# A two-layer trunk on one core: router and end in smaller pieces, heads in pairs

## The edit

The table of steps runs heads 0 to 7 in pairs, as heads 8 to 15 were. In the router, the four halves of `x` times gain are made by VectorE, in four places, in place of two whole products by GpSimd; GpSimd fetches the gain at an earlier signal, and clears the buffers of expert outputs, which VectorE did. The transposes of the second half of `x` stand between the router's first two parts, and two clock-keeping matmuls take the place of six. The last expert's last down tile goes bank by bank, so that each bank is copied as it ends. The final norm multiplies by the gain in halves, in another order. In every feed-forward, the last group's hidden values are split one half tile earlier in the order of ScalarE and VectorE.

```diff
-STEPS = {1: [("forget", 0)], 3: [("turn_forget", 0)], 5: [("bias", 0), ("turn", 0)], 6: [("scores", 0)], 7: [("scores", 1)],
-         8: [("probs", 0), ("scores", 2)], 9: [("probs", 1), ("scores", 3), ("values", 0)],
-         10: [("probs", 2), ("values", 1)], 11: [("probs", 3), ("values", 2)], 12: [("values", 3)],
-         13: [("turn", 1)], 14: [("scores", 4)], 15: [("scores", 5), ("probs", 4)],
-         16: [("scores", 6), ("probs", 5), ("values", 4)], 17: [("scores", 7), ("probs", 6), ("values", 5)],
-         18: [("turn", 2), ("probs", 7), ("values", 6)], 19: [("scores", 8), ("scores", 9), ("values", 7)],
+STEPS = {1: [("forget", 0)], 3: [("turn_forget", 0)], 5: [("bias", 0), ("turn", 0)],
+         6: [("scores", 0), ("scores", 1)],
+         8: [("probs", 0), ("probs", 1), ("scores", 2), ("scores", 3)], 9: [("values", 0), ("values", 1)],
+         10: [("probs", 2), ("probs", 3)], 11: [("values", 2), ("values", 3)],
+         13: [("turn", 1)], 14: [("scores", 4), ("scores", 5)],
+         16: [("probs", 4), ("probs", 5), ("scores", 6), ("scores", 7)], 17: [("values", 4), ("values", 5)],
+         18: [("turn", 2), ("probs", 6), ("probs", 7)],
+         19: [("scores", 8), ("scores", 9), ("values", 6), ("values", 7)],
          20: [("probs", 8), ("probs", 9), ("scores", 10), ("scores", 11)],
          21: [("turn", 3), ("probs", 10), ("probs", 11)], 22: [("scores", 12), ("scores", 13)],
          23: [("probs", 12), ("probs", 13), ("scores", 14), ("scores", 15)]}
...
         tile_in = [sem(f"tile_in{i}") for i in range(RAW_SLOTS)]
         hi_done, cut_done, half_used = sem("hi_done"), sem("cut_done"), sem("half_used")
         x_ready, h_ready = sem("x_ready"), sem("h_ready")
+        y_bank_done = sem("y_bank_done")
         down_done, square_by_act, counts_done = sem("down_done"), sem("square_by_act"), sem("counts_done")
         head_scaled = sem("head_scaled")
         unit_done, unit_added = sem("unit_done"), sem("unit_added")
...
         silu_before_cut = {2 * (up_tile(g) + 2) + CUT_SLOTS - 1: g for g in range(NG)}
         mult_before_cut = {2 * (up_tile(g) + 4) + CUT_SLOTS - 1: g for g in range(NG)}
-        hid_before_cut = {2 * (up_tile(g + 1) + 1 if g + 1 < NG else down_tile(g) - 1) + CUT_SLOTS: g
+        hid_before_cut = {2 * (up_tile(g + 1) + 1 if g + 1 < NG else down_tile(g) - 1) + CUT_SLOTS - (g + 1 == NG): g
                           for g in range(NG)}
         def per_trip(trip, step):
...
         def moe_trip(pass_no, e):
             return e + NE * pass_no
+        def clear_expert_outputs(eng):
+            eng.memset(spread[:, :].bitcast(F32), 0.0).then_inc(spread_ready, 1)
+            for half in range(2):
+                cols = slice(half * 512, (half + 1) * 512)
+                eng.memset(y_hi[:, cols].bitcast(F32), 0.0).then_inc(y_hi_done, 1)
+                eng.memset(y_lo[:, cols].bitcast(F32), 0.0).then_inc(y_done, 1)
         block = ctx.enter_context(nc.Block())
...
                         pool.wait_ge(proj_by_dve, 6 * layer + beta + 1)
                         rotate(pool, link, b, 1, rope_by_pool)
-            pool.wait_ge(rstd_ready, 9)
+            pool.wait_ge(var_ready, 9)
             pool.dma_start(gain[:, :], a["l1_norm_ffn"].partition_broadcast(P)).then_inc(gain_in, 16)
-            pool.wait_ge(gain_in, 16)
-            pool.wait_ge(unit_added, 24)
-            for t in range(TT):
-                pool.tensor_tensor(h[:, t, :], x[:, t, :], gain[:, :], ALU.mult).then_inc(h_ready, 1)
-            pool.wait_ge(h_ready, TT)
+            pool.wait_ge(hT_done, 4 * 4 + 4)
+            clear_expert_outputs(pool)
+            pool.wait_ge(h_ready, 2 * TT)
             pool.dma_start(gain[:, :], a["final_norm"].partition_broadcast(P)).then_inc(gain_in, 16)
...
             root(9, rstd_x)
             cut_hi(act, 2 * FFN0[1] + 4)
             act.wait_ge(rstd_ready, 10)
-            act.wait_ge(h_ready, TT)
-            for cols in (slice(0, WIDE), slice(WIDE, D)):
+            for half, cols in enumerate((slice(0, WIDE), slice(WIDE, D))):
                 for t in range(TT):
+                    act.wait_ge(h_ready, TT * half + t + 1)
                     act.activation(h[:, t, cols], h[:, t, cols], ACT.Copy, scale=rstd_x[:, t:t + 1]
                                    ).then_inc(h_scaled, 1)
             act.wait_ge(top_ready, 1)
...
                     if not (last and m >= 2 * PER_FFN):
                         cut_hi(act, 2 * FFN0[1] + m, trip)
-                act.wait_ge(half_used, 2 * (FFN0[1] + PER_FFN) + per_trip(trip, 2 * PER_FFN))
                 for half in range(2):
+                    if last and half == 0:
+                        act.wait_ge(y_bank_done, pass_no + 1)
+                    else:
+                        act.wait_ge(half_used, 2 * (FFN0[1] + PER_FFN) + per_trip(trip, 2 * PER_FFN))
                     act.copy(y_hi[0:CAP, half * 512:(half + 1) * 512], bank[6 + half][0:CAP, :]).then_inc(y_hi_done, 1)
             def most_tokens():
...
                 dve.tensor_tensor(r, r, newton[:, 0:n], ALU.mult).then_inc(rstd_ready, 1)
                 dve.wait_ge(rstd_ready, norm_no + 1)
+            def gained(t, half):
+                cols = slice(half * WIDE, (half + 1) * WIDE)
+                dve.tensor_tensor(h[:, t, cols], x[:, t, cols], await_gain(0)[:, cols], ALU.mult).then_inc(h_ready, 1)
             def sum_squares(t, link):
                 link(dve.tensor_tensor_reduce(out=square, in0=x[:, t, :], in1=x[:, t, :], scale=1.0 / D, scalar=0.0,
                                               op0=ALU.mult, op1=ALU.add, accum_out=ss[:, t:t + 1]))
...
             def final_norm(pass_no, link):
                 g = await_gain(1)
-                for t in range(TT):
-                    link(dve.tensor_tensor(final[:, t, :], x[:, t, :], g, ALU.mult))
+                def with_gain(t, half):
+                    cols = slice(half * WIDE, (half + 1) * WIDE)
+                    link(dve.tensor_tensor(final[:, t, cols], x[:, t, cols], g[:, cols], ALU.mult))
+                def mean_square(t):
                     dve.wait_ge(squares_done, TT * pass_no + t + 1)
                     dve.tensor_scalar(ss[:, t:t + 1], ss[:, t:t + 1], EPS, None, ALU.add).then_inc(var_ready, 1)
-                for t in range(TT):
-                    dve.wait_ge(root_ready, 11 + TT * pass_no + t)
-                    r, n = rstd_x[:, t:t + 1], newton[:, t:t + 1]
-                    link(dve.tensor_tensor(n, r, r, ALU.mult))
-                    link(dve.tensor_tensor(n, n, ss[:, t:t + 1], ALU.mult))
-                    link(dve.tensor_scalar(n, n, -0.5, 1.5, ALU.mult, ALU.add))
-                    dve.tensor_tensor(r, r, n, ALU.mult).then_inc(rstd_ready, 1)
-                    dve.wait_ge(rstd_ready, 11 + TT * pass_no + t)
+                def scaled(t):
+                    inverse_root(10 + TT * pass_no + t, rstd_x[:, t:t + 1], link, ss[:, t:t + 1])
                     cols = slice(WIDE, 2 * WIDE)
-                    dve.tensor_scalar(final[:, t, cols], final[:, t, cols], r, None, ALU.mult
+                    dve.tensor_scalar(final[:, t, cols], final[:, t, cols], rstd_x[:, t:t + 1], None, ALU.mult
                                       ).then_inc(out_by_dve, 1)
+                with_gain(0, 0)
+                mean_square(0)
+                with_gain(0, 1)
+                with_gain(1, 0)
+                mean_square(1)
+                scaled(0)
+                with_gain(1, 1)
+                scaled(1)
             def copy_transposed(stage, banks=range(4)):
...
                 cut_lo(dve, f0 + 3)
                 add_unit(4, 0)
                 add_unit(4, 1)
+                if layer:
+                    dve.wait_ge(unit_added, 22)
+                    gained(0, 0)
+                    gained(1, 0)
                 add_unit(5, 0)
                 copy_transposed(3 * layer + 2, (0, 1))
                 add_unit(5, 1)
...
             dve.wait_ge(x_ready, 4)
             mixer(1)
             sum_squares(0, link)
+            gained(0, 1)
             dve.wait_ge(square_by_act, 1)
             variance()
             copy_transposed(5, (2, 3))
...
             dve.wait_ge(mask_ready, 1)
             link(dve.tensor_tensor(dz, top[:, :, 1], top[:, :, 0], ALU.subtract))
             dve.tensor_tensor(dz, dz, rstd_x, ALU.mult).then_inc(top_ready, 1)
+            gained(1, 1)
             dve.wait_ge(pos_done, 1)
             link(dve.scalar_tensor_tensor(out=pos, in0=bank[7][:, 0:TT * NE].rearrange("p (t e) -> p t e", t=TT),
...
                                           pos[:, t, e0:e1].unsqueeze(2).to_broadcast([P, e1 - e0, CAP]), ALU.is_equal
                                           ).then_inc(pick_ready, 1)
-                dve.memset(spread[:, :].bitcast(F32), 0.0).then_inc(spread_ready, 1)
-                for half in range(2):
-                    cols = slice(half * 512, (half + 1) * 512)
```

(23 more changed lines are left out.)

## The program it belongs to

```python
for i in range(DEPTH):                                  # two layers, 256 tokens of 1024 values
    g_mix, w_in, b_f, mix_gain, w_out = mix_params[i]
    x = x + hybrid_mixer(rmsnorm(x, g_mix), w_in, b_f, mix_gain, w_out, cos, sin)   # 16 heads of 64
    h = rmsnorm(x, ffn_norms[i])
    x = x + (swiglu(h, *ffn_params[i]) if i % 2 == 0 else moe_swiglu(h, *ffn_params[i]))
return rmsnorm(x, final_norm)

def swiglu(h, w1, w3, w2):                              # 1024 -> 3584 -> 1024
    return (jax.nn.silu(h @ w1) * (h @ w3)) @ w2

# moe_swiglu: logits = h @ w_router (8 experts); each token goes to its top 2,
# gates = softmax of the two logits; y = sum of gate * swiglu of the expert
```

## Where the time went without the edit

| what | us |
|---|---|
| median of 3 runs (1573.80 to 1575.71) | 1574.51 |
| profiled execution, its own time | 1578.75 |
| its span in the trace | 1576.7 |
| TensorE matmuls busy | 1542.1 (98%) |
| VectorE busy | 1259.4 (80%) |
| ScalarE busy | 1027.9 (65%) |
| GpSimd busy | 21.7 (1%) |
| chain of waits: TensorE, VectorE, ScalarE | 90%, 6%, 1% |
| last output unit's last matmul starts | 542.21 |
| first expert's first matmul | 561.05 |
| last expert's last matmul starts | 1560.90 |

### Profiler output for the unedited kernel

The page is one execution under the profiler, slowest core; times in us unless marked ns, Lnnn a source line. Parts: engine busy times, 40 slices in busy tenths (PEclk is TensorE's granted clock), DMA queues, the critical chain, the costliest instruction groups (busy, mean ns, idle before and its releaser), DMA issues.

```text
span 1576.7 us, 21509 instructions
## 1 busy us (share of the span) xinstructions
PE 1542.1 (98%) x7174; PEld 1197.2 (76%) x7174; DVE 1259.4 (80%) x1593; ACT 1027.9 (65%) x1273; POOL 21.7 (1%) x44
## 2 busy tenths in 40 slices
PE   7999999999999999999999999999999999999996
PEld 6777788888777887777777777777777777777774
DVE  5668655445667889899889989989989989989996
ACT  4454544444456467777777777777777777777774
POOL 0010000000010100000000000000000000000000
PEclk9999999999999999999999999999999999999999
DMA  8333555555333259989999989989999988999991
GB/s 352 128 114 107 184 179 177 183 185 187 134 128 113 103 219 378 349 342 373 352 347 354 361 325 360 371 327 354 367 336 347 370 331 343 362 355 344 365 368 63
DMA packets 61388, 435.10 MB, mean 276 GB/s; under 512 B 7188, under 2 KB 7316, under 8 KB 8852
## 3 DMA queue, kind: packets, MB, share of 16 engines
q1 hardware_dynamic: 61044, 433.34, 73.1%
q0 software_dynamic: 288, 1.05, 0.2%
HBM read 433.31 MB, written 1.05 MB: 275 GB/s over the span
## 4 chain that ended last, share of the span: by engine, by line
PE 90%; DVE 6%; issue 2%; ACT 1%; DMA 0%; DVEq 0%; SPq 0%; ACTq 0%
PE bank L1268 26%; PE bank L1269 26%; PE bank L1270 26%; DVE w_lo L382 2%; PE bank L1571 2%; PE bank L1477 2%; PE bank L1582 1%; PE bank L1434 1%; PE bank L1436 1%; PE bank L1435 1%; ACT w_hi L377 1%; PE bank L1353 1%; PE bank L1352 1%; PE bank L1366 1%; PE bank L1304 1%
## 5 line engine op out<-in xcount | busy, mean ns | idle before, releaser
L382 DVE TENSOR_TENSOR w_lo<-raw,w_hi 128x1024 fp32r<-128x1024 f32 x820 | 986.4, 1223 | 211.3 <-ACT w_hi L377 201.9
L377 ACT CAST w_hi<-raw 128x1024 fp32r<-128x1024 f32 x820 | 854.8, 1051 | 390.0 <-PE bank L1270 385.3
L1268 PE MATMUL bank<-w_hi,hT_hi 128*112 128x512 f32 (+1 forms) x1312 | 530.1, 404 | 6.5 <-DVE w_lo L382 3.6
L1269 PE MATMUL bank<-w_lo,hT_hi 128*112 128x512 f32 (+1 forms) x1312 | 521.4, 397 | 0.0
L1270 PE MATMUL bank<-w_hi,hT_lo 128*112 128x512 f32 (+1 forms) x1312 | 520.5, 397 | 0.0
L1268 PEld LDWEIGHTS bank<-w_hi,hT_hi 128*112 128x112 f32 (+1 forms) x1312 | 236.9, 181 | 77.1 <-issue 6.2
L1270 PEld LDWEIGHTS bank<-w_hi,hT_lo 128*112 128x112 f32 (+1 forms) x1312 | 236.6, 180 | 70.8
L1269 PEld LDWEIGHTS bank<-w_lo,hT_hi 128*112 128x112 f32 (+1 forms) x1312 | 236.9, 181 | 64.7
L1268 PE MATMUL bank<-w_hi,hidT_hi 128*112 128x512 f32 (+1 forms) x560 | 222.6, 398 | 1.4 <-DVE hidT_lo L1043 1.4
L1270 PE MATMUL bank<-w_hi,hidT_lo 128*112 128x512 f32 (+1 forms) x560 | 220.6, 394 | 0.0
L1269 PE MATMUL bank<-w_lo,hidT_hi 128*112 128x512 f32 (+1 forms) x560 | 220.5, 394 | 0.0
(11 more groups left out here) (187 smaller groups left out, 837.2 us busy)
## 6 DMA issues: line engine op xcount, KB each, us to landing
raw<-in_l_experts SPq DMA_DIRECT2D x336, 1024.0 KB, 4.9
raw<-in_l_ffn SPq DMA_DIRECT2D x42, 1024.0 KB, 4.8
raw<-in_l_mix SPq DMA_DIRECT2D x31, 1024.0 KB, 4.9
const<-in_const SPq DMA_DIRECT2D x1, 1104.5 KB, 12.6
x_res<-in_x SPq DMA_DIRECT2D x2, 512.0 KB, 5.1
raw<-in_l_mix SPq DMA_DIRECT2D x2, 512.0 KB, 6.4
out<-raw SPq DMA_DIRECT2D x4, 256.0 KB, 2.5
gain<-in_l_norm_ffn POOLq DMA_DIRECT2D x1, 512.0 KB, 4.5
```

What stands on the lines that cost most here:

```text
L377: act.copy(w_hi[:, m % CUT_SLOTS, :], raw_half(m)).then_inc(hi_done, 1)
L382: dve.tensor_tensor(w_lo[:, m % CUT_SLOTS, :], raw_half(m), w_hi[:, m % CUT_SLOTS, :].bitcast(F32), ALU.subtract).then_inc(cut_done, 1)
L1268: pe.matmul(out, a_hi, hi, start=first, stop=False)
L1269: pe.matmul(out, a_hi, lo, start=False, stop=False)
```

## Measured

Faster: a run takes 0.68% less time than it did.

The changed kernel takes 1565.33 us (median of 5, 1562.88 to 1566.89) against 1574.51 us (median of 5, 1572.84 to 1576.14): ratio 0.9932, 95% interval [0.9918, 0.9946]. By the ratio that is 10.7 us less (8.5 to 12.9), more than forecast. The ratio is not the quotient of the two medians, which lie 9.2 us apart, inside its interval; 21 other executions of the kernel before have a median of 1576.0 us, 10.7 us above the changed kernel's. The profiled execution of the changed kernel took 1562.88 us, with a span of 1561.0 us.

The account below looks back on a forecast made before the run. TensorE, busy for 98% of the span, was taken to bound the kernel. Router 3, end 1.3, attention 1.8 and split 0.5 us sum to 6.6 us off 1574.5, so 1568 us, range 1564.5 to 1572.

Parts of the forecast that it names:

- attention in pairs: Attention of two layers: three stops fewer in each, where one head's scores delay TensorE's next product; saves 1.8 us.
- last group's split earlier: Feed-forwards: earlier split of the last group's values cuts TensorE's waits for low parts; 0.5 us, at most 1.4.
- router: Router and first gather: without GpSimd's products, low parts some 1.4 us earlier and TensorE's clock kept up; 3 us off.
- end: After the last matmul: adds to the residual about 1 us earlier, reordered norm some 0.3 us; 1.3 us off.
- The 0.3 us a stop: Attention: one head's scores delay the next product 0.2 us beyond their own 0.85 us, some 0.1 us more behind.
- The rival for a slower end: Pairs make TensorE wait at six places, 1 us each, and GpSimd's memsets block VectorE's router chain: about 1578 us; slower 0.04.
- Its other half: Router, in the slower case: memsets on GpSimd block VectorE's router chain as the products did; no separate size given.

## Looking back

### Why the prediction was right or wrong

The direction was right, the size was not: 6.6 us off was forecast, 10.7 us (8.5 to 12.9) were measured, which puts the time at 1563.8 us, below the range that began at 1564.5. The main cause of the measured outcome is that two heads' scores next to each other on TensorE take the time of one head's, 0.86 us against 0.85: eight pairs save 6.9 us, four new waits take 4.7 us of that, and with the fewer stops the attention ends 4.2 us shorter. The second is a wait in seven of the eight experts, priced at 0.5 us in all, that cost 3.2 us. Traces of seven kernels, with and without each part, give these terms:

| term | forecast | measured | from |
|---|---|---|---|
| attention in pairs | 1.8 | 4.2 | mean of three traces without pairs, 84.05 and 83.13 us in the two layers; with pairs, 81.70 and 81.31 |
| last group's split earlier | 0.5 | 3.2 | experts 999.9 us in three traces without, 996.7 in three with |
| router | 3 | 2.1 | mean of three traces without 17.13 us, with 14.98 us |
| end | 1.3 | 1.1 | mean of four traces without 15.81 us, of three with 14.71 us |
| sum | 6.6 | 10.6 | |

That the sum comes so near 10.7 us is in part luck: the attention in layer 1 and the router hold falls of TensorE's clock, which differ from trace to trace. At like clocks layer 1 gains 2.35 us (84.11 to 81.76) or 1.55 us (82.64 to 81.09), and both layers together 3.9 to 4.7 us.

**Attention: the step that failed.** The prediction priced only the stops, the places at which TensorE turns from a projection to the heads: three fewer in each layer, 1.8 us. The scores themselves it put at no change, as if a pair's took twice one head's. One head's scores take 0.85 us, a pair's 0.86 us, when they stand next to each other, so eight pairs give 6.9 us. Four new waits take 4.7 us in the changed kernel and 3.6 us with the pairs alone: ScalarE works off both heads' exponentials before it copies a finished projection for which TensorE waits. With the pairs alone the kernel took 1569.71 us against 1576.0, 5.7 us less (3.5 to 7.9). With other work put between two heads' scores in five of the eight steps, the number of stops unchanged, it took 1573.0 us: each head cost 0.85 us again, the attention of the two layers took 6.9 us more than with the pairs alone, and only 3.3 us of the whole gain were left. What the fewer stops are worth by themselves no run shows: 6.9 less 4.7 leaves 2.0 us of the 4.2, and 0.8 us of these are two waits of 0.41 us for a VectorE operation that are gone. The 0.3 us a stop was read at a head that lost more than others: two other single heads in that layer put off the next product by 0.95 us (47.54 to 48.49 and 79.22 to 80.17), 0.1 us beyond their own 0.85 and not 0.2. The trace of the kernel before already had the pairs' price: heads 8 and 9 were a pair there, and their scores took 0.86 us, up to the next row, with twice the matmuls of one head:

```profile
101.58 0.50 PE L1352 MATMUL bank<-work 64*128 64x128 f32 x4
101.90 0.61 PE L1353 MATMUL bank<-work 64*128 64x256 f32 x4
102.44 0.32 PE L1384 MATMUL bank<-work,probsT 128*128 128x64 f32 x1
```

The Trainium skill, "TensorEngine Tiling (Array Packing)", section Tiling Modes, says that with 64 rows the array acts as two tiles which can load weights and multiply in parallel. The trace agrees: four and four matmuls in 0.86 us, where two and two take 0.85 us. That the halves of the array are the reason is argued from the operands' 64 partitions and not shown; the runs show that neighbouring scores of two heads share their time, and that separated ones do not.

**The rival for a slower end.** It held that the pairs would make TensorE wait at six places, 1 us each. Four such waits came, 4.7 us in all in the changed kernel. They were outweighed by the 6.9 us that the prediction left out. Its other half, clearing on GpSimd in the way of the router, did not come: that runs at 525 us, ahead of the router, and one small VectorE operation beside it took 0.56 us in place of 0.17.

**Split: mis-sized.** The earlier split of each expert's last group of hidden values was counted at 0.5 us and bounded by the idle time that the profile shows, 1.4 us in seven waits. It was worth 3.2 us, so this term failed, too, and by more (2.7 us) than the attention's (2.4 us). Each such wait stretches the starts of two matmuls by 0.45 us, of which 0.20 us count as idle. With only this order changed the kernel took 1572.92 us against 1576.23, 3.3 us less (1.9 to 4.7). The idle time was no bound.

**Router: half right.** The prediction held that GpSimd's products of `x` and the gain block a small VectorE operation, and that without them the low parts come 1.4 us earlier and the clock stays up. The block is as forecast: with the products put back on GpSimd, the operation on 128x2 numbers took 2.19 us again, and the low parts came 6.01 us after the router's first matmul, where it is 4.58 us in the change: 1.4 us. The Trainium skill, "SBUF — State Buffer", section Who interferes with whom, says that VectorE shares a pair of ports with GpSimd, and that the later of two operations which need it waits for the whole of the other. This agrees with 2.19 us for an operation that else takes 0.16 us. But for the second half, the clock kept up and by it a shorter gather, no run shows that it was the change's doing. Of the kernels with the old router one ran it at 1.00 throughout (16.17 us), one at a mean of 0.90 (16.61 us) and one at 0.72 (18.60 us); with the new one it was 1.00 (13.52), 0.88 (14.24) and 0.70 (17.17). At like clocks the new router is 1.4 to 2.7 us shorter; up to 1 us of that is the clearing that no longer delays the first expert, which the prediction left out. With only the router changed the kernel took 1574.28 us against 1576.0, 1.9 us less (0.3 to 3.3) where 3 us were forecast.

**End: right.** It was to start the adds to the residual about 1 us earlier and to save 0.3 us in the norm. The adds start 1.27 us after the last matmul's end in place of 2.24 us, and from there to the start of the norm's last scaling it takes 7.74 us in place of 8.02. No run changes the end alone.

Why the clock falls in one execution and not in the next stays open: with the old router the wait ahead of it was 1.15 us both in a run that fell and in one that did not, and with the new one 0.41 us in a run that fell and 0.42 us in one that did not.

### What to carry to other kernels

Put two products with 64 rows that lie in the two halves of the partitions next to each other on TensorE, and look whether the pair takes the time of one. In these runs transposes or value products between them gave it back, and ScalarE, which took the exponentials of both heads first, gave TensorE four new waits. Price a wait of TensorE by the distance of its matmuls' starts, not by the idle time in the list: here 0.45 us against 0.20. And read a stretch in which the clock may fall from several executions, at like clocks, before a gain in it is put down to the change.

### What the runs showed of the hardware

- The mean granted clock in the router's 13 to 19 us differs between two runs with the same instructions there, 0.70 against 1.00, and their stretches by 3.65 us (17.17 against 13.52).
- Two heads' scores of 64 rows each, next to each other: 0.86 us; one head's: 0.85 us.
- Beside GpSimd's product over 128x1024 a VectorE operation on 128x2 numbers took 2.19 us in place of 0.16; fused operations with one operand in a bank (TensorE's output memory) took 1.65 us for four with and without it.
- Seven waits of TensorE listed with 0.20 us each moved the starts of its matmuls by 0.45 us each.
